# First sample steps merged into the last mixer group, and single waits in place of two barriers per layer

### Which function is being tuned?

```python
h = rmsnorm(x, g_mix); proj = h @ w_in
z, xm, o_pre, ig_pre, fg_pre = split(proj)
u, v = split(gelu(z)); v = rmsnorm(v);  y_gm = u * (tril(W_s) @ v + b)   # chunks of 128
conv = silu(causal_conv4(xm)); q, k, v = conv @ wq, conv @ wk, xm @ wv   # 4 heads x 128
hc, C, n, m = mlstm(q, k, v, ig, logsigmoid(fg), C0, n0, m0)             # matrix memory
y_ml = sigmoid(o_pre) * (rmsnorm(hc) + skip * conv)
x += concat(y_gm, y_ml) @ w_out
x += softmax(((rmsnorm(x) @ w_cq) @ mem_k.T) / 16) @ mem_v @ w_co        # 4 heads, 256 memory tokens
x += relu(rmsnorm(x) @ w_up)**2 @ w_down
```

### What does the change do?

The samples' first steps (parameters, causal convolution, gates, q/k/v products) move into the last group's `mixB` on PE, ACT and DVE, in four steps spread over its twelve. The barriers at the mixer's end and ahead of the attention go, and named waits take their place. The reload of the memory keys and values is issued in the last `mixA`, the load of `w_cq` a little later than before, and buffers are placed anew: six of the eight C0 pieces are loaded in or at the end of the mixer, the last two once the memory's transposes are done. In the cut diff, DVE's program gets the same merge and the same two waits as ACT's, and `pe_smp_first` ends with the products of q, k and v.

```diff
-        C0a = sb("C0a", [128, 2, 2, 4, 128], F32, [par_at[0]])
-        C0b = sb("C0b", [128, 2, 2, 4, 128], F32, [uT_at])
-        C0c = sb("C0c", [128, 4, 2, 4, 128], F32, [keep + 16384])
+        C0a = sb("C0a", [128, 4, 2, 4, 128], F32, [keep + 16384])
+        C0d = sb("C0d", [128, 2, 2, 4, 128], F32, [uT_at])
...
+        C0t = [C0a[:, i] for i in range(4)] + [C0b[:], C0c[:], C0d[:, 0], C0d[:, 1]]
-        mkb = sb("mkb", [128, 2, D], BF16, pl)
-        mvb = sb("mvb", [128, 2, D], BF16, pl)
+        mkb = sb("mkb", [128, 2, D], BF16, [uT_at])
+        mvb = sb("mvb", [128, 2, D], BF16, [uT_at + 4096])
...
-                if g == NG - 1 and r == 3:
-                    pool_cqo(e, l)
...
+                if g == NG - 1 and r == 7:
+                    pool_kvb(e, l)
...
-        def pe_smp(e, l):
+        def pe_smp_first(e, l):
+            G = l * NG + NG - 1
+            for r in range(RTOT - 2, RTOT):
+                b, k, full = ring(G, r)
+                e.wait_ge(s_rf[b], k + 1)
             e.wait_ge(SDVE.sem, SDVE.at(l, "hsum"))
+            e.wait_ge(SACT.sem, SACT.at(l, "zj"))
...
+        def pe_smp(e, l):
+            e.wait_ge(s_mends, 3 * (l + 1))
+            e.wait_ge(s_xa, 2 * GT * NG * (l + 1))
             e.wait_ge(SACT.sem, SACT.at(l, "qv"))
...
-        def dve_smp(e, l):
+        def dve_smp(e, l, first):
...
+            if first:
+                SDVE.inc(e.tensor_reduce(out=mask32[:], in_=identf[:].rearrange("p (h s) -> p s h", h=4), axis=AX.X, op=ALU.add),
+                         l, "mask")
+                after("mask")
+                SDVE.inc(e.tensor_copy(out=hsum[:].rearrange("p (h s) -> p h s", h=4),
+                                       in_=mask32[:].unsqueeze(1).to_broadcast([128, 4, 32])), l, "hsum")
+                yield
+                pe("par")
+                SDVE.inc(e.tensor_copy(out=par[:], in_=PS[:, 0, 0:5]), l, "par")
+                e.wait_ge(s_sld, 512 * (l + 1))
...
+                tt("pr0", prod[:, 0:3, :], cs[:], rb[:, 0:3, :], ALU.mult)
...
+                yield
+                act("th")
...
+                yield
+                act("e1")
+                ts("dg", dg[:], identf[:], g(8), ALU.mult)
+                yield
+                return
+            e.wait_ge(s_mends, 3 * (l + 1))
...
         def pool_smp(e, l):
...
-            for i in range(4, 8):
+            for i in range(4):
                 e.wait_ge(s_cso[i], 16 * (l + 1))
...
         def sp_smp_rows(e, l):
...
-            b, k, _ = ring(G, RM + 1)
-            e.wait_ge(s_rf[b], k + 1)
-            c_load(e, l, 2)
-            c_load(e, l, 3)
             e.wait_ge(s_rfull, ring_z(l, 1)[2])
-            for i in range(4, 8):
+            for i in range(4):
                 c_load(e, l, i)
             e.wait_ge(s_szero, 3 * (l + 1))
...
-            c_load(e, l, 0)
-            c_load(e, l, 1)
+            c_load(e, l, 4)
+            e.wait_ge(s_op, 4 * (G + 1))
+            c_load(e, l, 5)
...
         def pe_memkv(e, l):
...
+                if i < NMK * l + 2:
+                    e.wait_ge(SACT.sem, SACT.at(l, "k"))
...
+                if q == 2:
+                    e.wait_ge(s_mst, 64 * (l + 1))
...
         def pe_program(e):
...
-                        for _ in pe_mixB(e, l, g):
-                            pass
+                        merge(pe_mixB(e, l, g), 12, pe_smp_first(e, l), NSE)
                 pe_mix_end(e, l)
-                nb += 1
-                barrier(e, nb)
                 merge(pe_smp(e, l), NSMP, pe_memkv(e, l), NMK)
-                nb += 1
-                barrier(e, nb)
+                for b in range(2):
+                    e.wait_ge(s_mev[b], NMK // 2 * (l + 1))
                 merge(pe_att(e, l), NATT, pe_atts(e, l), NATS)
...
         def act_program(e):
...
+                e.wait_ge(s_cso[5], 16 * (l + 1))
+                e.wait_ge(s_sst, 272 * (l + 1))
...
         def sp_program(e):
...
                 sp_mix_end(e, l)
-                nb += 1
-                barrier(e, nb)
+                e.wait_ge(s_mfull, NMK * l + 4)
+                c_load(e, l, 6)
+                c_load(e, l, 7)
                 sp_smp(e, l)
-                nb += 1
-                barrier(e, nb)
+                e.wait_ge(SPE.sem, SPE.at(l, "op1"))
+                e.wait_ge(s_mfull, NMK * (l + 1))
                 sp_att(e, l)
```

More of the change, by code:

```diff
@@ L223, in build_nc @@
         zj = sb("zj", [128, 128], F32, pl)
+        ymix = sb("ymix", [128, 2, 128], BF16, pl)
+        ymixTs = sb("ymixTs", [128, 8, R], BF16, pl)
         assert pl[0] <= uT_at
@@ L235, in build_nc @@
         assert pl[0] <= hT_at
-        C0a = sb("C0a", [128, 2, 2, 4, 128], F32, [par_at[0]])
-        C0b = sb("C0b", [128, 2, 2, 4, 128], F32, [uT_at])
-        C0c = sb("C0c", [128, 4, 2, 4, 128], F32, [keep + 16384])
-        C0t = [C0a[:, 0], C0a[:, 1], C0b[:, 0], C0b[:, 1]] + [C0c[:, i] for i in range(4)]
+        C0a = sb("C0a", [128, 4, 2, 4, 128], F32, [keep + 16384])
+        C0d = sb("C0d", [128, 2, 2, 4, 128], F32, [uT_at])
         qmask = sb("qmask", [128, 4, R, R], F32, [hT_at + 8 * GW * 2])
-        pl = [par_at[0] + 8192]
+        prod = sb("prod", [128, 4, 128], F32, [cacc_at + 4096])
+        pl = [par_at[0]]
+        C0b = sb("C0b", [128, 2, 4, 128], F32, pl)
         mask32 = sb("mask32", [128, 32], F32, pl)
+        vn = sb("vn", [128, 128], F32, [pl[0]])
         hsum = sb("hsum", [128, 128], F32, pl)
@@ L246, in build_nc @@
         par = sb("par", [128, 5], F32, pl)
-        prod = sb("prod", [128, 4, 128], F32, pl)
         s1 = sb("s1", [128, 128], F32, pl)
@@ L254, in build_nc @@
         qvk = sb("qvk", [128, 3, 128], F32, pl)
+        dg = sb("dg", [128, 128], F32, pl)
+        assert pl[0] <= par_at[1]
+        pl = [par_at[1]]
+        C0c = sb("C0c", [128, 2, 4, 128], F32, pl)
         wv_s = sb("wv_s", [128, 128], F32, pl)
         kk = sb("kk", [128, 128], F32, pl)
-        vn = sb("vn", [128, 128], F32, pl)
-        dg = sb("dg", [128, 128], F32, pl)
         decbc = sb("decbc", [128, 128], F32, pl)
         wvm = sb("wvm", [128, 4, 128], F32, pl)
-        ymix = sb("ymix", [128, 2, 128], BF16, pl)
-        ymixTs = sb("ymixTs", [128, 8, R], BF16, pl)
         sample_end = pl[0]
+        C0t = [C0a[:, i] for i in range(4)] + [C0b[:], C0c[:], C0d[:, 0], C0d[:, 1]]
         early_at = end - 16384 - 2 * 4096
@@ L383, in build_nc @@
                     + sum([["qC%d" % i] + ["kv%d" % (i // 2)] * (i % 2 == 0) for i in range(8)], []) + ["ym0", "ym1", "op0", "op1"])
-        SACT = Steps(sem("sample_act"), ["uv", "th", "e0", "ln", "e1", "e3", "cxT", "qv", "k",
+        SACT = Steps(sem("sample_act"), ["uv", "zj", "th", "e0", "ln", "cxT", "e1", "e3", "qv", "k",
                                          "ym0", "ym1"])
         SPOOL = Steps(sem("sample_pool"), ["hz", "vr0", "vrs", "hr0", "hrs"])
-        SDVE = Steps(sem("sample_dve"), ["mask", "hsum", "num0", "par", "pr0", "pr1", "cv", "cb", "gif", "fab", "ca0", "cab", "xmb", "cask",
-                                         "lf", "a", "m", "am", "im", "dg", "vn", "gm", "ymg", "osh",
+        SDVE = Steps(sem("sample_dve"), ["mask", "hsum", "par", "pr0", "pr1", "cv", "cb", "gif", "fab", "ca0", "cab", "xmb", "cask",
+                                         "lf", "a", "m", "am", "im", "dg", "num0", "vn", "gm", "ymg", "osh",
                                          "qmask", "decbc", "qk", "qn", "wv", "wvm0", "d1", "d2", "d3", "d4", "rec", "cv1", "cn1",
@@ L1310, in sp_mix_end @@
             e.dma_start(out=O["n_p"][l], in_=nend[0:4, :]).then_inc(s_mst, 16)
-        NSMP = 15
+        NSMP, NSE = 12, 4
         KVB = (2, 3, 5, 6)
@@ L1349, in act_smp_in @@
             e.wait_ge(SACT.sem, SACT.at(l, "uv"))
-            e.activation(out=zj[:], in_=uvs[:, 1, :], func=AF.Square, accum_out=gs[:, 0:1])
+            SACT.inc(e.activation(out=zj[:], in_=uvs[:, 1, :], func=AF.Square, accum_out=gs[:, 0:1]), l, "zj")
         def pool_cqo(e, l):
@@ L1354, in pool_cqo @@
             e.dma_start(out=Wcq[:], in_=I["w_cq"][l].rearrange("(k p) n -> p k n", p=128)).then_inc(s_wcq, 16)
-        def pe_smp(e, l):
+        def pe_smp_first(e, l):
[3 more added lines that the diff above has]
+                e.wait_ge(s_rf[b], k + 1)
             e.wait_ge(SDVE.sem, SDVE.at(l, "hsum"))
-            e.matmul(PS[:, 3, 0:4], lhsT=sel4[:, :], rhs=bif[:, :], start=True, stop=True)
-            SPE.inc(e.matmul(PS[:, 3, 4:5], lhsT=hsum[:, :], rhs=gs[:, 0:1], start=True, stop=True), l, "par")
+            e.wait_ge(SACT.sem, SACT.at(l, "zj"))
+            e.matmul(PS[:, 0, 0:4], lhsT=sel4[:, :], rhs=bif[:, :], start=True, stop=True)
+            SPE.inc(e.matmul(PS[:, 0, 4:5], lhsT=hsum[:, :], rhs=gs[:, 0:1], start=True, stop=True), l, "par")
+            yield
             yield
             e.wait_ge(SDVE.sem, SDVE.at(l, "xmb"))
-            dst = PS[:, 2, :].bitcast(BF16)
+            dst = PS[:, 0, :].bitcast(BF16)
             for c in range(2):
```

(87 more changed lines are left out.)

### What does the profiler show before the change?

One profiled execution on the slowest core, in us unless ns is written; L12 is line 12 of the kernel. 1 busy time (PEld: TensorE's weight loads), 2 busy tenths in 40 slices (PEclk: granted clock), 3 DMA queues, 4 the chain that ended last, 5 costly groups with the idle time before them and its releaser, 6 DMA issues.

```text
span 2281.4 us, 37987 instructions; the slowest of 8 cores (2245.8 to 2281.4 us)
## 1 busy us (share of the span) xinstructions
PE 1932.4 (85%) x12658; PEld 1056.3 (46%) x12658; DVE 1085.1 (48%) x2519; ACT 899.9 (39%) x1994; POOL 672.9 (29%) x864
## 2 busy tenths in 40 slices
PE   3799887556898999999968989855679899999998
PEld 2466554323345454545425656532234454545453
DVE  2555776538745222222226686754784523131307
ACT  2655754345545111111107566633455530303033
POOL 3333332010025333333323443411002351515052
PEclk9799987778999999999977888977899999999999
DMA  9467006358557131311053000166765721313103
GB/s 161 97 105 135 32 1 131 84 155 279 175 196 121 19 56 19 56 19 19 1 74 55 2 1 1 30 130 167 241 203 191 147 52 24 51 24 51 19 1 149
DMA packets 135864, 198.15 MB, mean 87 GB/s; under 512 B 11334, under 2 KB 94230, under 8 KB 135676
## 3 DMA queue, kind: packets, MB, share of 16 engines
q0 software_dynamic: 62688, 65.84, 19.1%
q1 hardware_dynamic: 72988, 129.90, 17.9%
HBM read 239.64 MB, written 22.04 MB: 115 GB/s over the span
## 4 chain that ended last, share of the span: by engine, by line
PE 66%; DVE 13%; issue 7%; ACT 6%; DMA 5%; POOL 1%; DVEq 0%; another core or an unknown queue 0%; SPq 0%; ACTq 0%; POOLq 0%
PE PS L2160 20%; PE PS L2179 19%; PE PS L765 6%; PE PS L1744 4%; PE PS L1770 3%; DVE KV L2021 2%; PE PS L609 2%; DMA Win<-w_in 2%; PE PS L1844 1%; DMA qb<-hqd 1%; PE PS L575 1%; ACT hct L934 1%; DVE cacc L998 1%; DVE hn L481 1%; PE PS L671 1%
## 5 line engine op out<-in xcount | busy, mean ns | idle before, releaser
L2160 PE MATMUL PS<-hfT,Wup 128*128 128x420 bf16 (+1 forms) x2560 | 454.9, 339 | 1.9 <-ACT hfT L2203 1.9
L2179 PE MATMUL PS<-Wdn,aT 128*128 128x512 bf16 x2048 | 445.1, 380 | 0.0
L2222 ACT ACTIVATE rl<-PS 128x420 f32<-128x420 f32 (+1 forms) x320 | 164.9, 515 | 622.8 <-PE PS L2160 618.5
L2160 PEld LDWEIGHTS PS<-hfT,Wup 128*128 128x128 bf16 x2560 | 249.8, 98 | 196.4 <-issue 4.4
L2323 POOL TENSOR_TENSOR aT<-rl 128x420 bf16<-128x420 f32 (+1 forms) x320 | 285.5, 894 | 161.1 <-ACT rl L2222 161.0
L2179 PEld LDWEIGHTS PS<-Wdn,aT 128*128 128x128 bf16 x2048 | 200.1, 98 | 244.5 <-issue 5.7
L2272 DVE TENSOR_TENSOR xP<-PS,xP 128x512 f32<-128x512 f32 x256 | 174.4, 690 | 212.9 <-PE PS L2179 212.7
L2263 DVE TENSOR_TENSOR xS<-PS,xS 16x512 f32<-16x512 f32 x64 | 41.2, 679 | 434.1 <-PE PS L2171 433.4
L765 PE MATMUL PS<-Wout,hT 128*128 128x512 bf16 x512 | 141.8, 429 | 0.0
L1263 POOL TENSOR_TENSOR small<-small,mhalf 128x4 f32<-128x4 f32 x32 | 69.6, 2176 | 240.5 <-DVE small L1100 240.5
L609 PE MATMUL PS<-hT,Win 128*128 128x256 bf16 x1024 | 124.4, 279 | 3.0 <-DVE cV L1071 2.0
(11 more groups left out here) (331 smaller groups left out, 2843.0 us busy)
## 6 DMA issues: line engine op xcount, KB each, us to landing
KV<-ck SPq DMA_DIRECT2D x32, 1024.0 KB, 8.2
KV<-cv SPq DMA_DIRECT2D x32, 1024.0 KB, 5.7
qb<-hqd SPq DMA_DIRECT2D x32, 512.0 KB, 5.5
Wup<-w_up POOLq DMA_DIRECT2D x16, 1024.0 KB, 8.7
Wdn<-w_down POOLq DMA_DIRECT2D x16, 1024.0 KB, 15.6
xP<-xp SPq DMA_DIRECT2D x8, 1024.0 KB, 10.6
Win<-w_in POOLq DMA_DIRECT2D x8, 1024.0 KB, 26.8
y_p<-yo SPq DMA_DIRECT2D x16, 512.0 KB, 2.6
```

The costliest lines, as they stand in the source:

```text
L2160: ins = e.matmul(ps[:, 0:t1 - t0], lhsT=Wup[:, c % 3, kk, fc * 128:(fc + 1) * 128], rhs=hfT[:, kk, t0:t1], start=kk == 0, stop=kk == 7)
L2179: ins = e.matmul(ps, lhsT=aT[:, fc, j * 128:(j + 1) * 128], rhs=Wdn[:, (2 * fq + fc // 4) % 3, fc % 4, hf * 512:(hf + 1) * 512], start=fc ...
L2222: e.activation(out=rl[:, q % 2, 0:t1 - t0], in_=PS[:, i % 6, 0:t1 - t0], func=AF.Relu).then_inc(s_ff[i % 6], 1)
```

### How fast was the old version?

| what | before |
|---|---|
| three timed runs | 2276.72, 2392.79, 2483.92 us (median 2392.79) |
| the profiled execution's own time | 2283.09 us |
| its span, slowest core (core 5) | 2281.4 us; all cores 2245.8 to 2281.4 |
| PE busy / DVE / ACT / POOL | 85% / 48% / 39% / 29% |
| chain that ended last | PE 66%, DVE 13%, issue 7%, ACT 6%, DMA 5% |
| 410 to 425 us: PE busy, granted clock | 2.08 of 15 us, 0.50 |
| 425 to 465 us: PE busy, DVE busy | 25.70, 24.96 of 40 us |

### What was predicted before the run?

The prediction took a chain of waits, not an engine, to bound the stretches between projection and attention. 36 plus 2, less 18, gave 20 us gained: 2283 to 2263 us, range 2230 to 2390 us.

### Faster or slower?

The edit hardly moved the run time (+0.27%).

| what | before | after |
|---|---|---|
| median of 18 runs each, same chip | 2283.53 us | 2287.22 us |
| ratio | | 1.0027, 95% interval 1.0016 to 1.0039 |
| the profiled execution's own time | 2283.09 us | 2285.24 us |
| span of its slowest core | 2281.4 us (core 5) | 2283.5 us (core 3) |
| median span of its eight cores | 2262.4 us | 2274.8 us |

The change costs a quarter of a per cent, about 6 us.

What follows compares the result with a forecast made beforehand.

Steps and rivals of the forecast that it cites:

- the stretch from the mixer's end to the samples' query mask: Between last output projection and attention, each layer: bound by a chain of waits, 26.8 and 19.1 us, 45.9 together.
- 36 us leave the path: Ahead of the attention, over both layers: what goes of 45.9 us if state exits and query transpose keep 5 a layer.
- SyncE puts the row wait on VectorE: Last group: VectorE's second sample step, ahead of the second tile's score mask, waits for all the samples' rows.
- Its size, 4.5 us a layer: VectorE's forecast stall in the last group, waiting for the samples' rows: 4.5 us.
- the rows land near 391 us: Layer 0, last group: with two fewer C loads ahead, rows land near 391 us instead of about 395.
- the woven steps cost about 4.5 us a layer by themselves: Last group: VectorE's own steps, ScalarE's tables and TensorE's short products add about as much as the 4.5 us stall.
- the single waits give 2 us: Second barrier, replaced by named waits: worth perhaps 1 us a layer, 2 in the sum.
- The way to the other side: Reload, w_cq and C loads delay rows; last groups stall some 30 us each: near 2305 us; slower by over 2%: 0.07.
- 18 were charged: Last group, both layers: row stall plus the woven steps' own cost, 9 us a layer, 18 in all.

### Why was the prediction wrong, and in which step?

A gain of 20 us, to 2263 us, was forecast; measured was 0.27% more time. Main cause: VectorE takes its program in order, and a sample step woven ahead of the last group's second score mask waits for the samples' state rows, which land late. It stood still for 19.0 us in layer 0 and 13.2 in layer 1 (medians of eight cores), and the prompt's work on TensorE and ScalarE waited behind it. With the twelve row transfers issued ahead of the C0 loads and nothing else changed, the stalls were 3.9 and 2.8 us and the kernel took 2260.45 us, 0.9922 of the time before the change.

Point by point (a "mask" is the score mask of one of the last group's two tiles):

- **That the stretch from the mixer's end to the samples' query mask is bound by waits and the first steps can leave it**: right. From the mixer's closing step to the query mask the time fell from 17.2 and 16.4 us to 2.4 in both layers.
- **That 36 us leave the path**: right for the slowest core, from which it was read (24.3 us fell to 2.4 there in layer 0, 16.3 to 2.4 in layer 1), and too much for the eight. The medians give 14.8 and 14.0, 28.8 together: in layer 0 the slowest core's stretch was long because the reload came last in it, and five of the eight cores had under 18.
- **That SyncE puts the row wait on VectorE**: right as a mechanism, and it was named. **Its size, 4.5 us a layer, is the step that failed**; it measured 19.0 and 13.2. The prediction said that with two fewer C0 loads ahead of them the rows land near 391 us. It took the issue time of a C0 load, 8.84 us for four, from the old trace as a constant. In the changed kernel four took 26.52 us on the slowest core (12.7 to 26.5 over the eight), and the rows landed at 403: the change itself had moved the reload of the memory keys and values into that stretch, and GpSimd's transfers held 69% of the DMA engines' time where they had held 41%. In layer 1 the four loads took 10.23 us there, and the first small row behind them took another 13.15 (4.0 to 13.2 over the eight).

  With the reload issued later, behind GpSimd's part of the last group, the last row was issued 17.7 us sooner in layer 0 (9.5 us after the first mask against 27.2) and 10.6 in layer 1, and the ratio to the kernel before was 0.9943. Even so a 0.1 KB row took 11.3 us to land on one core, behind 2 MB of C0 in the same queue. This agrees with the Trainium skill's page "DMA: Bandwidth & Descriptors", section "Queues, rings and completion order", by which each DMA engine consumes the descriptors of a ring in ring order.

  The load of w_cq, of 2 MB, had moved too: it is issued as the first mask starts (370.12 and 370.23 us on the slowest core), where it was issued 16.6 us ahead of it (361.50 and 378.12). It was not put back alone, so its share of the 10.8 us of stall that are left in layer 0 with the late reload is not known. A smaller part of the miss is the choice of core: in the old kernel the last row was issued 14.5 us after the first mask on the slowest core in layer 0, the earliest of all, and 18.0 us after it in the median.
- **That the woven steps cost about 4.5 us a layer by themselves**: somewhat low. The masks less the stall stand 12.9 us apart against 8.6 in layer 0, and the rest of the group takes 1.7 us longer: 6.0 us; layer 1 gives 6.5. Two loads of ScalarE's function tables are among it, 1.28 us each, the second of which holds back the group's own activation by about 0.6 us (it could have started at 407.98 us and starts at 408.55). The Trainium skill's page "ScalarE: Activation LUTs", section "What ACT_TABLE_LOAD costs", gives about 1283 ns for a load, and the trace agrees. It adds a drain of about 1380 ns, about 2.66 us for a switch, and here the trace does not agree: both loads and the two activations between them take 3.07 us (405.37 to 408.44).
- **That the single waits give 2 us**: about right as far as it can be seen. From the samples' last mixer product on VectorE to the reduction of the attention's first scores it went from 30.4 to 29.7 us in layer 0 and from 30.3 to 28.8 in layer 1. The barriers alone were not put back.
- **The way to the other side** (rows so late that both groups stall some 30 us each, near 2305 us): its mechanism is the one that came, with 19 and 13 us of stall. It had no chance of its own. That 2287 us lies inside the stated range of 2230 to 2390 us is no merit of the sum: the range was that wide for the spread of the earlier timings.

The sum with the measured terms: 28.8 us left the path and some 2 came from the single waits. Against that the last group grew by 25.0 and 19.7 us from its first mask to the closing step, 44.7 where 18 were charged; 32.2 of it is the stall. That is a loss of about 14 us, and the whole way up to the attention did get longer by 10.5 us in layer 0 (106.8 to 117.3) and by 4.1 in layer 1 (107.0 to 111.1), 14.6 together. The time rose by 6 us only, and the 8 us between stay open. In the two profiled executions the median span of the eight cores grew by 12.4 us and the slowest core's by 2.1, but that is no general levelling: the slowest core ended a median 12.1 us behind the middle of the eight in 16 executions of the changed kernel, and 11.4 and 14.2 us behind it in 18 and 9 executions of the kernel before, in later sessions.

Among the changed kernels the stretch and the time go together. Against the kernel of the change, the way from the first mask to the attention was shorter by 27.4 us over both layers with the rows issued first, by 23.8 with the first steps behind the group, and by 19.7 with the reload issued later; the ratios give 24, 23 and 19 us. With both the rows first and the reload later it is 29.9 us against 24 by the ratio, and ratios are uncertain by some 0.3%, or 7 us.

Weaving was not needed for the gain either: with the first steps run behind the last group, the rows as late as ever, the kernel took 2267.84 us, ratio 0.9926, where the woven one with early rows has 0.9922. The intervals overlap almost fully. What pays in both is the shorter way behind the mixer, from which a barrier, the wait for the stores and the reload have gone; how much each of the three gives was not measured apart.

### What carries over to other kernels?

Work woven into a busy in-order engine brings its waits along: ahead of the merge, look up when each thing that it waits for lands, and put small transfers that gate it ahead of the large ones in the issuing engine's program. A transfer's time read from the old trace holds only as long as its neighbours stay; if the same change moves other traffic beside it, do the sum again with that traffic in it. And take a stretch from all cores, not only from the slowest.

### What did the runs show of the hardware?

The time that SyncE takes to issue a DMA is no fixed cost. Four loads of 512 KB, by the same instructions, took it 5.45 us with the reload issued later, 14.69 with the rows issued first, and 26.52 in the changed kernel; a single load took 19.41 us there, while GpSimd's queue held 69% of the DMA engines' time. A small transfer can be held in the same way: one of 24 KB took 13.15 us to issue, with GpSimd's queue at 83%. SyncE issues its transfers one after the other, so a small one behind a held one in the program is not even issued. A quick issue can move the wait instead of ending it: a row of 0.1 KB landed 1.9 us after its late issue in the changed kernel, and took 11.3 us after an early one behind the same loads.
